# First layer of a five-layer transformer kernel: VectorE's order of modulation sums, splits and attention steps changed

**Trace summary.** How to read it: one execution, slowest core, us unless ns; L and a number is a source line. 1 busy time by engine, 2 the same in 40 slices (tenths; PEclk the granted TensorE clock), 3 DMA queues, 4 the chain that set the end, 5 groups by cost and what they waited for, 6 DMA issues and landing times.

```text
span 1582.4 us, 24451 instructions
## 1 busy us (share of the span) xinstructions
PE 1529.5 (97%) x9323; PEld 1323.2 (84%) x9332; DVE 1182.4 (75%) x1708; ACT 788.3 (50%) x1049; POOL 109.5 (7%) x111
## 2 busy tenths in 40 slices
PE   2989999999999999999999999999999999999999
PEld 1867888889988888899888888888888888889998
DVE  6896877789478777865687777968777788676666
ACT  2453444356364344565543445565434577655544
POOL 0150000000000000011000000220000063200000
PEclk9989999999999999999999999999999999999999
DMA  9946877956257888573479885446888655345550
GB/s 389 364 139 262 322 291 294 394 191 236 81 213 301 340 305 328 208 271 132 162 300 339 304 322 214 154 153 255 338 321 314 239 177 183 121 146 201 184 186 27
DMA packets 54908, 383.78 MB, mean 243 GB/s; under 512 B 6420, under 2 KB 6932, under 8 KB 9264
## 3 DMA queue, kind: packets, MB, share of 16 engines
q1 hardware_dynamic: 50976, 363.75, 61.2%
q0 software_dynamic: 3856, 18.97, 3.4%
HBM read 381.62 MB, written 4.22 MB: 244 GB/s over the span
## 4 chain that ended last, share of the span: by engine, by line
PE 88%; DVE 6%; DMA 3%; ACT 1%; issue 1%; POOL 1%; SPq 0%; ACTq 0%; DVEq 0%
PE PS L2402 30%; PE PS L1996 25%; PE PS L2460 17%; PE PS L2017 3%; PE PS L2147 2%; DMA CST<-cst_in 1%; PE PS L2222 1%; PE PS L2197 1%; DMA adar<-ada 1%; PE PS L2438 1%; DVE wlo L1433 1%; DVE adar L1458 1%; PE PS L2174 1%; PE PS L2075 1%; DMA raw<-ada 1%
## 5 line engine op out<-in xcount | busy, mean ns | idle before, releaser
L1433 DVE TENSOR_TENSOR wlo<-raw,whi 128x2048 fp32r<-128x2048 f32 x225 | 516.4, 2297 | 148.7 <-ACT whi L972 148.4
L972 ACT ACTIVATE whi<-raw 128x2048 fp32r<-128x2048 f32 x230 | 438.8, 1911 | 184.8 <-PE PS L2460 116.8
L1996 PE MATMUL PS<-hhi,whi 128*128 128x256 f32 x1040 | 300.0, 289 | 1.5 <-DVE wlo L1433 1.5
L1996 PE MATMUL PS<-hlo,whi 128*128 128x256 f32 x1040 | 294.7, 283 | 0.0
L1996 PE MATMUL PS<-hhi,wlo 128*128 128x256 f32 x1040 | 294.6, 283 | 0.0
L1458 DVE CUSTOM_DVE_ANT_0 adar<-adar,CB 128x1024 f32<-128x1024 f32 x232 | 276.5, 1231 | 9.6 <-DMA adar<-ada 9.6
L2402 PE MATMUL PS<-whi,hhi 128*128 128x512 f32 x704 | 278.3, 395 | 2.0 <-ACT hhi L1021 2.0
L2402 PE MATMUL PS<-wlo,hhi 128*128 128x512 f32 x704 | 274.2, 390 | 0.0
L2402 PE MATMUL PS<-whi,hlo 128*128 128x512 f32 x704 | 274.0, 390 | 0.0
L1996 PEld LDWEIGHTS PS<-hhi,whi 128*128 128x128 f32 x1040 | 199.9, 192 | 8.1 <-issue 7.2
L1996 PEld LDWEIGHTS PS<-hlo,whi 128*128 128x128 f32 x1040 | 200.0, 192 | 1.7 <-issue 1.2
(11 more groups left out here) (261 smaller groups left out, 2094.8 us busy)
## 6 DMA issues: line engine op xcount, KB each, us to landing
raw<-weights SPq DMA_DIRECT2D x234, 1024.0 KB, 6.8
adar<-ada SPq DMA_DIRECT2D x104, 1024.0 KB, 6.7
adar<-ada POOLq DMA_DIRECT2D x12, 1024.0 KB, 5.3
raw<-ada SPq DMA_DIRECT2D x4, 1024.0 KB, 15.3
bias_rows<-bias_of_distance POOLq DMA_DIRECT2D x1, 3072.0 KB, 17.8
adar<-bias_rows POOLq DMA_DIRECT2D x8, 256.0 KB, 3.2
CST<-cst_in SPq DMA_DIRECT2D x1, 1128.0 KB, 22.7
CB<-c_in SPq DMA_DIRECT2D x2, 512.0 KB, 3.9
```

The lines of the kernel that those rows point to most:

```text
L972: act.activation(whi[:, u % CV, :], raw[:, u % RAW, :], ACT.Copy).then_inc(hi_done, 1)
L1433: v.tensor_tensor(wlo[:, u % CV, :], raw[:, u % RAW, :], whi[:, u % CV, :].bitcast(F32), ALU.subtract).then_inc(lo_done, 1)
L1996: m = pe.matmul(o, w(a), h(b), start=first and k_ == 0, stop=last and k_ == 2, skip_group_check=True)
```

**Old kernel.**

- median of 3 runs: 1581.45 us (1579.76 to 1584.36)
- profiled execution, own time: 1584.28 us
- its span, mean granted TensorE clock: 1582.4 us, 0.99
- busy: PE / PEld / DVE / ACT / POOL: 97% / 84% / 75% / 50% / 7%
- chain that ended last: PE 88%, DVE 6%, DMA 3%
- `adar<-ada` loads from GpSimd's queue: 12 issues, 5.3 us to landing

**Task.**

```python
mod = silu(c) @ ada_w[i] + ada_b[i]                 # 6 x 1024 numbers per layer
sh1, sc1, g1, sh2, sc2, g2 = split(mod, 6)
h = rmsnorm(x, norm_gain[i, 0]) * (1 + sc1) + sh1
q, k, v = split(h @ swa_w_in)                       # rope on q and k
scores = einsum(q, k) * hd ** -0.5                  # masked to a band of 128
probs = softmax(concat([scores, sinks]))[..., :-1]
x = x + g1 * (einsum(probs, v) @ swa_w_o)
h = rmsnorm(x, norm_gain[i, 1]) * (1 + sc2) + sh2
x = x + g2 * ((silu(h @ w_g) * (h @ w_u)) @ w_down)
```

**Patch.** On VectorE, in the first layer's attention: the low half of the fifth projection unit (`lo(u0 + 4)`) goes ahead of the first masking and of unit 5's first modulation half; the first half of unit 6 goes behind the last rotation, the second behind the fourth reciprocals; both halves of unit 7 go behind the last masking; unit 8's halves come behind unit 7's; unit 9's halves go to between the residual sums. On GpSimd the loads of unit 7 are issued after the fourth and the fifth normalisation, those of units 8 and 9 after the eighth. On ScalarE the high half of the first feed-forward unit goes from the middle of the pairs to behind the last pair, that of the second one residual sum later. No operation is added or removed.

```diff
--- before.py
+++ after.py
@@ -924,17 +924,12 @@
                         normalise(p)
                         if l == 0 and p == 1:
                             first_ada(6, 1)
-                        if l == 0 and p == 3:
-                            first_ada(7, 0)
-                            first_ada(7, 1)
-                        if l == 0 and p == 4:
-                            first_ada(8, 0)
-                        if l == 0 and p == 5:
-                            first_ada(8, 1)
-                        if l == 0 and p == 6:
-                            first_ada(9, 0)
-                        if l == 0 and p == 7:
-                            first_ada(9, 1)
+                        if l == 0 and p in (3, 4):
+                            first_ada(7, p - 3)
+                    if l == 0:
+                        for a in (8, 9):
+                            first_ada(a, 0)
+                            first_ada(a, 1)
                 if kind == "b2":
                     bias_load(0)
                     bias_load(1)
@@ -1184,7 +1179,8 @@
                     exps(4)
                     mixed_hi(2)
                     probs_copy(3)
-                    hi(u0 + 8 if l else f0)
+                    if l:
+                        hi(u0 + 8)
                     exps(5)
                     mixed_hi(3)
                     probs_copy(4)
@@ -1337,8 +1333,10 @@
 
 
                 for i in range(1, OUT_UNITS):
-                    if not whole_out(l) or i == 1:
-                        hi(plan.uout[l] + i + 2 if l else f0 + 1)
+                    if not whole_out(l):
+                        hi(plan.uout[l] + i + 2)
+                    elif i < 3:
+                        hi(f0 + i - 1)
                     squares(plan.norm[l] + 1, i - 1)
                 norm(plan.norm[l] + 1, l, 1)
 
@@ -1680,12 +1678,12 @@
                         lo(u0 + 3)
                         rope(0)
                         rope(1)
+                        lo(u0 + 4)
+                        mask_max(0)
                         ada_read(4)
                         ada_sum(5, 0, 1)
-                        mask_max(0)
-                        lo(u0 + 4)
+                        mask_max(1)
                         lo(u0 + 5)
-                        mask_max(1)
                         recips(0)
                         rope(3)
                         recips(1)
@@ -1696,25 +1694,24 @@
                         mask_max(3)
                         mask_max(4)
                         recips(3)
+                        rope(5)
                         ada_read(5)
                         ada_sum(6, 0, 0)
-                        rope(5)
                         mask_max(5)
+                        recips(4)
                         ada_sum(6, 1, 0)
-                        recips(4)
-                        ada_read(6)
-                        ada_sum(7, 0, 1)
                         mask_max(6)
                         recips(5)
-                        ada_sum(7, 1, 1)
+                        ada_read(6)
                         mask_max(7)
                         recips(6)
+                        ada_sum(7, 0, 1)
+                        recips(7)
+                        ada_sum(7, 1, 1)
                         ada_read(7)
                         ada_sum(8, 0, 0)
-                        recips(7)
                         ada_sum(8, 1, 0)
                         ada_read(8)
-                        ada_sum(9, 0, 1)
                         lo(plan.uffn[l])
                     else:
                         lo(u0 + 3)
@@ -1872,8 +1869,9 @@
                 for i in range(OUT_UNITS - 1):
                     if i and not whole_out(l):
                         lo(plan.uout[l] + i + 2)
+                    if l == 0 and i:
+                        ada_sum(9, i - 1, 1)
                     if l == 0 and i == 2:
-                        ada_sum(9, 1, 1)
                         ada_read(9)
                     v.wait_ge(pe_unit, plan.uout[l] + i + 1)
                     if i == 0:
```

**Effect.** About level: a run takes 0.24% more time than it did.

| | before | after |
|---|---|---|
| median of the runs | 1580.79 us (8 runs) | 1585.52 us (8 runs) |
| lowest and highest | 1579.76, 1584.36 | 1584.33, 1586.27 |
| ratio to before, 95% interval | | 1.0024 (1.0015 to 1.0032) |
| profiled execution, own time | 1584.28 us | 1585.54 us |
| its span | 1582.4 us | 1583.7 us |

The change made the kernel slower by about 0.24%; a gain of 4.2 us was forecast.

What follows compares the result with a forecast made beforehand. In the first layer's attention TensorE was not taken as the limit: it stands still where VectorE or GpSimd is late. 1581.45 - 6.5 + 2.3 = 1577.2 us, 8 in 10 between 1573.8 and 1581.0.

Steps and rivals of the forecast that it cites:

- The pairs end 6.5 us earlier: First layer's attention: three waits of TensorE shrink, so the output projection ends about 6.5 us sooner.
- the one for the fifth unit's low half: TensorE's 1.5 us wait in the projection goes as the low half precedes the first masking; 0.9 us kept.
- the one for the fifth rotation: Third value product's 3.1 us wait mostly goes, as the rotation no longer stands behind a modulation half: 2.8 us.
- the one for the seventh pair's GpSimd product: TensorE's 2.9 us wait shrinks by 2.8, as two unit seven halves and their load wait leave the way.
- VectorE, not TensorE, is last in the tail: End of the attention: units eight and nine queue on VectorE behind the last GpSimd product, 2.4 us per half.
- The last residual sum starts near 138 us, 2.3 us given back: End of the attention: with loads landing 5.2 us after issue, it starts near 138 instead of 142.2 us.
- the strongest way to slower: Loads of units eight and nine meet released weight loads; two 3 us delays give about 1583 us; slower 0.09.

Runs made afterwards that it cites:

- early moves alone: Kernel before with fifth unit's low half and first masking ahead of unit 5's first half, fifth rotation ahead of unit 6's: 1579.18 us, ratio 0.9990.
- the last two experiments: Changed kernel with unit 8 and 9 modulation loads ahead of weight loads, 1578.78 us; changed kernel with 30 idle TensorE products before the sum of squares, 1584.82 us.

**Why the prediction was wrong.**

The forecast was 1577.2 us, 4.2 us faster than before; measured were 1585.52 us against 1580.79, a ratio of 1.0024 (1.0015 to 1.0032), slower.

**Main cause.** The change moved the sums of modulation unit 9 in between the residual sums that close the first layer's attention, and its two 1 MB loads with them. They were now issued at 122.8 and 125.2 us, 1.4 and 3.9 us after the weight loads of the feed-forward part had begun (121.4 us), and shared the DMA engines with them (96% busy, 380 GB/s). They could be used 10.3 and 12.9 us after their issue; in the kernel before the same kind of load took 5.2 us. VectorE stood 4.9 and 1.6 us before the two sums, and the last residual sum started at 144.5 us, 2.3 us later than before (142.2), although TensorE had the products ready 6.3 us sooner. With nothing changed but that the weight loads waited until unit 9 had landed, the loads took 5.9 us, the last residual sum started at 139.7 us, and the kernel took 1579.63 us instead of 1585.52 (5.9 us less; 5.2 by the ratios to before, 0.9991 and 1.0024). With only the late units moved and all else as before it took 1587.64 us, ratio 1.0044 (1.0027 to 1.0061), and its feed-forward part started at 149.5 us as in the changed kernel (149.4): the whole loss is in that part of the change. ScalarE's high halves stood where they were in that run, so their move is not the cause. The Trainium skill says in "DMA: Bandwidth & Descriptors", section "Rules for kernel authors", that transfers issued from SP, ACT and GpSimd all run on the same 16 DMA engines and interleave; the trace agrees, with 10.3 and 12.9 us beside the weight loads and 5.9 us without them.

**The pairs end 6.5 us earlier: right in sum, not in its terms, and in part by luck.** The last block of output products started at 118.3 instead of 124.6 us, 6.3 us earlier. The forecast took this from three waits of TensorE: 0.9 us of the one for the fifth unit's low half, 2.8 of the one for the fifth rotation, 2.8 of the one for the seventh pair's GpSimd product. The first two waits went (1.5 and 3.1 us to none and 0.2), but those for GpSimd's products grew from 2.9 to 4.1. From 57 us to that block TensorE stood still for 4.7 us instead of 7.5, and was busy for 56.7 instead of 60.1 at a granted clock of 1.00 instead of 0.92, which the forecast left out. In the profiled before, eight output products at 100.9 us and again at 117.0 us took 3.3 us, at half clock; after, none took longer than 2.0. The first of these pieces cost little: behind it VectorE had waited only 0.2 us for the scores. The second held TensorE until 121.3 us, though GpSimd's product was ready at 120.1. So by an estimate from these rows (0.2 and 1.2) about 1.4 of the 6.3 us are the clock of one execution, and 5 us the new order. The early moves alone brought the last residual sum forward by 2.3 us (forecast 3.7), as the waits for GpSimd's products grew from 2.9 to 5.4 us and one group of eight output products ran at half clock (3.5 us); the move of units 7 to 9 alone brought the output products forward by 4.9 us (119.7 against 124.6; forecast 2.8), the same 1.4 us of clock included.

**VectorE, not TensorE, is last in the tail: right in kind.** TensorE waited 7.6 us in front of the sum of squares, for VectorE.

**The last residual sum starts near 138 us, 2.3 us given back: wrong, and this is the step that failed.** The forecast let each of unit 9's loads land 5.2 us after its issue, so that VectorE would not stand still for them between the residual sums. VectorE's count without waits was right: 144.5 less the 4.9 and 1.6 us of its waits is 138.0. The landing was mis-sized: 10.3 and 12.9 us. The 5.2 us had been read from a stretch in which unit 9's loads were issued at 116.2 and 120.0 us, 7 us and more before the weight loads that the output units release began (127.7 us), so none of these ran beside them. The collision was named as the strongest way to slower, but held for unlikely (0.09) and priced at two delays of 3 us and 1583 us, although the forecast's own 6.5 us bring the start of those weight loads forward from 127.7 to about 121 us, while unit 9's loads are asked for only behind unit 8's sums; the extra landing times were 5.1 and 7.7 us, of which 6.5 us became waiting.

**Not in the forecast: the clock at the end of the attention.** While TensorE stood still for 7.6 us its granted clock fell to the lower level (1.2 GHz), and the sum of squares and the warm-up ran at it. With 30 idle products in the gap the clock stayed at 1.00 from 136 to 150 us, and the way from the last residual sum to the feed-forward part took 3.93 instead of 4.89 us. That is the small part: the kernel still took 1584.82 us. The page "TensorE: Matmul & The Clock Gate" of the Trainium skill, section "Part 1: The HAM clock gate", says that the clock follows how busy the array has been; the trace agrees here, with 0.55 granted in the 7 us after the standstill and 1.00 in the same 7 us with the filler. It does not agree everywhere: in the second layer's mixer 0.57 was granted from 364 to 368 us, though TensorE had been busy all of the 24 us before.

**Sum.** Of the loss at the start of the feed-forward part, 3.3 us, 2.3 us are the late last residual sum and 1.0 us the clock. In the second layer the same instructions are 3.4 us late at 340 us and 3.7 at 390, but from 409 us on only 1.2 us, for both profiled executions ran a piece of that layer's mixer at half clock, and that of before the longer one. Stretches of the kernel before, then of the kernel after:

```profile
364.00:368.00 4.00, 4.00 (x36) 4.00 (x35) 2.91 (x5) 2.52 (x3) 1.11 (x1) 1.00 0.75 229
...
386.00:391.00 5.00, 4.95 (x73) 4.81 (x74) 4.93 (x4) 2.89 (x4) 0.00 (x0) 0.60 0.15 28
391.00:394.00 3.00, 3.00 (x17) 3.00 (x16) 2.90 (x4) 1.79 (x2) 0.00 (x0) 0.53 0.80 314
```

```profile
364.00:368.00 4.00, 4.00 (x23) 4.00 (x23) 3.33 (x4) 3.30 (x4) 0.71 (x2) 0.57 0.59 238
```

From ScalarE's first high halves behind that layer's first norm to those behind its second norm it took 130.65 us before, 128.51 after, and 128.17 with the early moves alone, where the granted clock was 1.00 throughout. So the two pieces cost 2.5 and 0.3 us. The profiled execution of before lies 3.5 us above its median: 2.5 us are this piece, and the 1.0 us left is near the 1.4 us estimated above for the half clock in its pairs. If that holds, a usual execution of before reaches the feed-forward part about 1 us earlier than the profiled one, and 3.3, 0.3 and 1.0 us make 4.6 of the 4.7 us between the medians. This last step is an estimate: no execution of before nearer to its median was profiled.

**What a repair is worth.** With the modulation loads asked for ahead of the weight loads, two of them into a tile that is idle by then, and unit 9's first half summed ahead of the residual sums, the changed kernel took 1578.78 us, ratio to before 0.9982 (0.9972 to 0.9993), and VectorE waited for no load between the residual sums. So the order of work in the pairs is worth a little, once unit 9's loads do not follow the weight loads. The last block of output products started 6.6 us earlier than before and the feed-forward part 4.7 us earlier, but only 2.3 us are left in the medians. By estimate most of that difference lies between profiled executions and medians: that of before is, as above, 1.0 us late at this point, and that of the repaired kernel, 1577.48 us, is 1.3 us below its median. What VectorE still costs is already in the 4.7 us: its last residual sum (137.5 us) starts 2 us behind the end of the output products. That the late moves add anything to the early ones is not shown: with the early moves alone the ratio to before was 0.9990 (0.9980 to 1.0000).

**What to carry to other kernels.**

When work is moved behind a point that releases large transfers, price its own loads by what runs beside them there, not by their landing time in the old place: here 5.2 us became 10.3 and 12.9. List what each semaphore releases near the new place, and whether it is issued ahead of the moved load. A load that the critical chain needs goes ahead of loads that are needed later, by an earlier free buffer or by holding the others back; three added lines that held back the weight loads took the changed kernel from 1585.52 to 1579.63 us. And compare the granted clock of two profiled executions before their instruction times: one of them may be 3.5 us from its median, as here.

**What the runs showed of the hardware.**

- Two 1 MB loads of one queue, issued beside 1 MB weight loads of another, took 10.3 and 12.9 us to be usable with 380 GB/s moved over the stretch; with the weight loads held back the median was 5.9 us.
- TensorE's granted clock fell after standstills of similar length in some places and not in others: after 2.2 us at about 102 us it stayed at 1.00 in the changed kernel, but with the idle products in the later gap, and the same 2.2 us before it, the next eight output products took 3.11 instead of 1.89 us. In the second layer's mixer it fell to 0.57 (364 to 368 us) in the changed kernel behind 24 us without any standstill. Such a piece cost from 0.3 to 2.5 us and moves between kernels whose instructions there are the same.
- Whole executions differ by it. Of 19 executions of the kernel before, timed beside the last two experiments, the 12 of 1579.1 to 1581.4 us had a mean granted clock of 0.994 or 0.995, the six of 1583.9 to 1584.2 us had 0.990, and one of 1583.0 us 0.992.
